# Two-layer diffusion backbone on 8 cores: one pair more of scores ahead in layer 0's latent attention, and layer 1's fillers laid out anew

## Chip, cores, metric

The kernel runs on the 8 cores of one Trainium2 chip as one program. Each core works on its own share of the tokens, and no data passes between cores. The metric is the device time of the slowest core, in microseconds (us).

## What is computed

Two layers of a backbone run over context tokens and over noisy latent tokens, with shared weights.

```
layer(x, cond):
    sh1, sc1, g1, sh2, sc2, g2 = split(silu(cond) @ mod_w + mod_b)
    h = rms_norm(x) * (1 + sc1) + sh1
    layer 0: mixed = [conv_31_taps(glu(h)), diff_attention(h)] @ w_out
    layer 1: mixed = attention_with_sink(h) @ w_out      (a window of 128 for latents)
    x = x + g1 * rms_norm(mixed)
    h = rms_norm(x) * (1 + sc2) + sh2
    x = x + g2 * rms_norm((silu(h @ w_gate) * (h @ w_up)) @ w_down)
```

Layer 0's latents attend to all 1024 latents of their sample and 256 cached context tokens. Outputs are x of both kinds and the context's keys and values of both layers.

## The kernel before

Each core holds three groups of 512 token columns, x in fp32 with 1024 channels as 8 chunks of 128 partitions: g = 0 and 1 are context (two sequences of 256 each), g = 2 is a window of 512 latents. TensorE (PE) multiplies 128x128 weight tiles with 128x512 activations into eight PSUM banks of 128x512 fp32. ScalarE (ACT) does exponentials, SiLU, squares and copies out of PSUM; VectorE (DVE) does scaling, adding, rotary embedding and the division of the attention outputs; GpSimd (POOL) only issues the weight transfers, in a fixed list, into a ring in SBUF; SP issues the other transfers. Each piece of the list waits until the pieces whose ring space it takes are used.

The five programs (`pe_program`, `act_program`, `dve_program`, `pool_program`, `sp_program`) are written out by hand in the same order. Each engine executes its own strictly in order. Work that should fill a stage is a generator, and `pull(filler, n)` takes n units of it at that place on each engine. Semaphores carry "ready" and "free" events; `bank(key, pool)` takes the next bank of a pool in rotation and waits until its last holder is freed.

**Layer 0's latent attention** (`s0_scores`, `s0_taps`, `s0_out`, and the loop `for u in range(80)`) has 80 steps: 8 blocks n (4 heads, two halves of the queries) of 10 steps r each. A pair of steps has one `s0_scores` (L695, 4 matmuls into two banks of pool (0, 1, 2)); ACT turns each bank into probabilities (`expo`, L1016, one per step), and `s0_out` (L727, 4 matmuls a step) multiplies them with the values into banks 4 and 5, which DVE frees in `heads_apart` (L1502 to L1510) at the next block's r = 0. Between them stand 124 matmuls of the convolution (`s0_taps`, L708, bank 3), ten `mod_piece` (L422) and seven `turned` (L439), both in bank 6, and two norms of the context (`norms`: squares on ACT, L976; sums on PE, L402; `added` on DVE, L1436 and L1438; `scaled`, L1420). Scores run one pair ahead of the steps that use them.

**Layer 1's attentions** of the context are `attn1(0)` and `attn1(1)`: 16 pairs of steps i each. A pair has `scores1` (L826), two exponentials, `turned` (L439, banks (4,)), and two `out1` (L843); DVE has `heads_out` (L1529 to L1535) and `pair_in` (L1539, a copy of the transposed heads into h). The fillers are: `fs`, the second half of the latents' FFN of layer 0 (`ffn_window`: 22 units of gate or up, 8 matmuls each, L407; 8 units of down, 11 matmuls, L506; one last); `ns`, the 22 units of the norm ("f", 0, 2) -> ("a", 1, 2) behind it; `out_a`, the output projection of g = 0 (L469, one bank, (5,)); `ps`, the 14 units of the latents' q, k and v (`proj1(2)`, L407 and L413, banks (5, 6, 7), with the rotary embedding: `swap` on PE, L430, `roped` on DVE, L1545 to L1551). They are laid out by the step number i in three loops that stand alike in the PE, ACT and DVE programs. Then the latents' own attention `attn_s1` follows.

In such a norm, unit 0 is the root on ACT (L983, L987), units 1 to 8 add one chunk each to x on DVE, units 2 to 9 square it on ACT, units 4 to 11 sum on PE, unit 12 is the second root, units 13 to 20 scale on DVE, and 14 to 21 shift on ACT (L994).

## Time and profile before

| what | value |
|---|---|
| median of 3 runs | 1324.88 us (1324.28 to 1325.11) |
| the profiled execution's own time | 1323.48 us |
| its span on the slowest core (3) | 1321.8 us |
| spans of the cores | 1312.3 to 1321.8 us |
| PE busy | 1161.8 us, 88% |
| DVE busy | 541.8 us, 41% |
| ACT busy | 590.4 us, 45% |
| POOL busy (issuing transfers) | 94.6 us, 7% |
| share of PE in the chain that ended last | 71% |

The span runs from the first to the last instruction; the execution's own time has 1.7 us around it. A share is an average over stages with different limits, so a stage is read by itself: its stretch of the trace gives the busy time of each engine and the TensorE clock that was granted, and the table of waits says which engine stood still and what ended it. A granted clock of 1.00 is 2.4 GHz, 0.50 is 1.2 GHz.

### The profile page before, as it was taken

Reading aid. Unit: us, or ns where it says so; the run is one execution under the profiler, and the core shown is the slowest. Engines: PE = TensorE matmul, PEld = TensorE weight load, DVE = VectorE, ACT = ScalarE, POOL = GpSimd, SP = SyncE. Lnnn points to the kernel's source line nnn. Section 1 sums busy time; section 2 is a strip of 40 time slices with the busy share of each in tenths; the row PEclk is TensorE's granted clock in tenths of the full one; section 3 lists DMA queues with packets and bytes.
Section 4 is the critical chain, followed back from the end, with each engine's and each line's share of the span. In section 5 each row is a group of like instructions: output and inputs, shape, how many; then the busy total and the mean of one; then the engine's idle time right before and its main releaser. Section 6 shows DMA issues by size and latency. Waiting matters only on the chain.

```text
span 1321.8 us, 21428 instructions; the slowest of 8 cores (1312.3 to 1321.8 us)
## 1 busy us (share of the span) xinstructions
PE 1161.8 (88%) x7570; PEld 581.9 (44%) x7570; DVE 541.8 (41%) x1128; ACT 590.4 (45%) x1135; POOL 94.6 (7%) x178
## 2 busy tenths in 40 slices
PE   1689889898878999999999999767879899999995
PEld 0233444344444444444444444324445455555543
DVE  1225676734665252021356013546774411012248
ACT  2345566356566643211355358455676412211132
POOL 1000001000000000000011011001000000000100
PEclk9689889998799999999999999879879999999998
DMA  9856986546564634352486678625203163335233
GB/s 179 167 158 149 191 150 104 87 65 99 101 105 80 109 58 81 64 96 40 71 138 103 128 136 140 116 49 90 54 1 64 24 100 60 64 64 98 44 69 135
DMA packets 37863, 126.65 MB, mean 96 GB/s; under 512 B 7680, under 2 KB 10880, under 8 KB 31360
## 3 DMA queue, kind: packets, MB, share of 16 engines
q0 software_dynamic: 27104, 103.43, 47.4%
q1 hardware_dynamic: 10656, 21.85, 4.9%
q8 instruction: 64, 1.05, 0.3%
q14 instruction: 39, 0.32, 0.1%
HBM read 217.16 MB, written 11.53 MB: 173 GB/s over the span
## 4 chain that ended last, share of the span: by engine, by line
PE 71%; DVE 10%; ACT 7%; issue 6%; DMA 6%; DVEq 0%; ACTq 0%; SPq 0%; POOLq 0%
PE ps L407 36%; PE ps L506 15%; PE ps L469 5%; PE ps L413 3%; DVE s_tdve L1436 2%; PE ps L402 2%; PE ps L708 2%; DMA s_ring<-modw 2%; PE ps L607 1%; DMA s_x<-xp 1%; DVE s_x L1438 1%; PE ps L422 1%; PE ps L727 1%; ACT s_m L1016 1%; DMA s_gnt<-gn 1%
## 5 line engine op out<-in xcount | busy, mean ns | idle before, releaser
L407 PE MATMUL ps<-s_h,s_ring 128*128 128x512 bf16 (+1 forms) x2736 | 569.8, 367 | 20.1 <-ACT s_h L994 7.3
L407 PEld LDWEIGHTS ps<-s_h,s_ring 128*128 128x128 bf16 x2736 | 267.8, 99 | 305.9 <-issue 40.1
L1610 DVE TENSOR_TENSOR s_r<-s_tact,ps 128x512 bf16<-128x512 f32 (+1 forms) x114 | 72.4, 636 | 363.5 <-PE ps L407 335.9
L506 PE MATMUL ps<-s_r,s_ring 128*128 128x512 bf16 (+1 forms) x912 | 185.4, 358 | 0.5 <-DVE s_m L1610 0.5
L1109 ACT ACTIVATE s_tact<-ps 128x512 f32<-128x512 f32 (+1 forms) x132 | 73.7, 559 | 231.5 <-PE ps L407 231.3
L998 ACT ACTIVATE s_m<-ps 128x512 f32<-128x512 f32 (+2 forms) x128 | 70.5, 551 | 148.8 <-PE ps L506 74.5
L506 PEld LDWEIGHTS ps<-s_r,s_ring 128*128 128x128 bf16 x912 | 89.0, 98 | 89.4 <-issue 1.2
L976 ACT ACTIVATE s_sqr<-s_m 128x512 bf16<-128x512 f32 (+1 forms) x104 | 60.6, 594 | 70.2 <-DVE s_m L1618 63.1
L469 PE MATMUL ps<-s_h,s_ring 128*128 128x512 bf16 (+1 forms) x384 | 86.6, 372 | 5.2 <-ACT s_m L998 3.2
L402 PE MATMUL ps<-s_sqr,s_ones 128*128 128x512 bf16 (+1 forms) x200 | 70.2, 388 | 23.8 <-ACT s_sqr L976 22.7
L1016 ACT ACTIVATE s_m<-ps 128x512 bf16<-128x512 f32 x112 | 61.7, 596 | 50.6 <-PE ps L695 33.4
L1436 DVE SCALAR_TENSOR_TENSOR s_tdve<-s_m,s_mpar,s_rstd 128x512 f32<-128x512 f32 (+1 forms) x96 | 67.3, 701 | 36.4 <-ACT s_rstd L987 36.4
L976 ACT ACTIVATE s_sqr<-s_x 128x512 bf16<-128x512 f32 (+1 forms) x96 | 56.5, 608 | 54.1 <-DVE s_x L1438 37.1
L1420 DVE SCALAR_TENSOR_TENSOR s_tdve<-s_x,s_mpar,s_rstd 128x512 f32<-128x512 f32 (+1 forms) x88 | 60.6, 722 | 31.1 <-ACT s_rstd L987 19.0
L1966 POOL DMA_DIRECT2D s_ring<-w_gu x66 | 34.9, 530 | 444.2 <-PE ps L407 208.1
L1438 DVE TENSOR_TENSOR s_x<-s_x,s_tdve 128x512 f32<-128x512 f32 (+1 forms) x96 | 62.2, 648 | 10.0
L1016 ACT ACTIVATE s_r<-ps 128x512 bf16<-128x512 f32 (+1 forms) x112 | 56.1, 565 | 18.8 <-PE ps L826 17.8
L469 PEld LDWEIGHTS ps<-s_h,s_ring 128*128 128x128 bf16 x384 | 37.3, 101 | 47.8 <-issue 13.3
L1618 DVE TENSOR_TENSOR s_m<-s_m,ps 128x512 f32<-128x512 f32 (+1 forms) x48 | 30.7, 642 | 55.6 <-PE ps L506 54.0
L422 PE MATMUL ps<-s_sc,s_ring 128*128 128x2 bf16 x768 | 23.2, 164 | 33.1 <-DMA s_ring<-modw 18.7
L994 ACT ACTIVATE s_h<-s_tdve,s_mpar 128x512 bf16<-128x512 f32 (+1 forms) x64 | 42.5, 690 | 8.0 <-DVE s_tdve L1420 7.7
L402 PEld LDWEIGHTS ps<-s_sqr,s_ones 128*128 128x128 bf16 x200 | 19.6, 99 | 54.9 <-issue 39.5
(134 smaller groups left out, 1036.4 us busy)
## 6 DMA issues: line engine op xcount, KB each, us to landing
s_ring<-w_gu POOLq DMA_DIRECT2D x66, 512.0 KB, 7.1
s_ring<-modw POOLq DMA_DIRECT2D x24, 1024.0 KB, 10.6
s_ring<-w_down POOLq DMA_DIRECT2D x48, 352.0 KB, 5.7
s_ring<-w_in POOLq DMA_DIRECT2D x10, 1024.0 KB, 10.6
s_ring<-w_out POOLq DMA_DIRECT2D x8, 1024.0 KB, 10.0
s_x<-xp SPq DMA_DIRECT2D x2, 2048.0 KB, 21.3
s_ring<-w_q POOLq DMA_DIRECT2D x4, 1024.0 KB, 10.1
yT<-s_x SPq DMA_DIRECT2D x16, 256.0 KB, 2.0
```

What stands on the lines that cost most here:

```text
L402: e.matmul(bk[:, 0:W], ones_t[:, :], SQ[(key, "sq", c)][:, 0:W], start=c == 0, stop=c == 7).then_inc(*PE_DONE.mark(*ev))
L407: m = e.matmul(out, wv[:, k, c0:c0 + 128], h[:, k, s0:s0 + W], start=k == 0, stop=k == 7)
L469: m = e.matmul(bk[:, 0:W], wv[:, k, (c % 4) * 128:(c % 4 + 1) * 128], hT[:, g, k, 0:W], start=k == 0, stop=k == 7)
L506: m = e.matmul(bk[:, 0:W], wv[:, j, :], hid(l, j, g, W), start=j == 0, stop=j == JH - 1)
L976: e.activation(out=buf[:, 0:W], in_=src, func=AF.Square, bias=0.0, scale=1.0).then_inc(*ACT_DONE.mark((key, "sq", c)))
L998: e.activation(out=out, in_=src, func=AF.Copy, bias=0.0, scale=1.0).then_inc(*ACT_DONE.mark(*marks, ("free", ev)))
L1016: e.activation(out=p[:, 0:W], in_=PS[key][:, 0:W], func=AF.Exp, bias=0.0, scale=0.125).then_inc(*ACT_DONE.mark(pkey, ("free", key)))
L1109: e.activation(out=t[:, 0:W], in_=PS[key][:, 0:W], func=AF.Silu, bias=0.0, scale=1.0).then_inc(*ACT_DONE.mark(key + ("silu",), ("free", key)))
L1420: e.scalar_tensor_tensor(t[:, 0:W], x, par(l, n, c, g), RS[(key, "rstd")][:, 0:W], ALU.mult, ALU.mult).then_inc(*DVE_DONE.mark((key, "t", ...
L1436: e.scalar_tensor_tensor(t[:, 0:W], M[:, g, c, 0:W], par(l, 2 if kind == "m" else 5, c, g), RS[(key, "rstd")][:, 0:W], ALU.mult, ALU.mult) ...
L1438: e.tensor_tensor(xT[:, g, c, x0:x0 + W], xT[:, g, c, x0:x0 + W], t[:, 0:W], ALU.add).then_inc(*DVE_DONE.mark(("x", key, c), ("free", (key ...
L1610: e.tensor_tensor(hid(l, j, g, W), TA[ks][:, 0:W], PS[ku][:, 0:W], ALU.mult).then_inc(*DVE_DONE.mark(("hid", l, g, j), ("free", ku), ("fre ...
```

## The change

It has three parts.

1. Layer 0's latent attention: the scores take their banks in rotation from four, `S0_BANKS` (0, 1, 2, 3), which the `mod_piece` and `turned` of the loop now share; the taps of the convolution go to bank 6. PE issues scores two pairs ahead, ACT's exponentials run three steps ahead instead of two.
2. Layer 1: in `attn1(0)` `fs` is pulled once in every one of the 32 steps, and `ns` not at all. In `attn1(1)` all of `ns` is pulled in steps 0 to 14, `out_a` from step 0 as before, and `na` and `ps` start at step 15 instead of 12, with `ps` in four of five steps. The same loop stands in the programs of PE, ACT and DVE.
3. Two kinds of work change engines: the eight adds of x in the norm ("f", 0, 2) go from DVE to POOL, behind the issue of piece ("q", 1, 0, 1) in its list, and `pair_in` of `attn1(1)` goes from DVE to ACT.

```diff
@@ -259,6 +259,7 @@
     DVE_DONE = signal("dve_done")
+    POOL_DONE = signal("pool_done")
     FIRST = signal("first_landed")
@@ -375,6 +376,8 @@
     NORM_UNITS = 22
+    POOL_ADDS = ("f", 0, 2)
+    S0_BANKS = (0, 1, 2, 3)
     SHIFT_DVE = (("b", 0, 0), ("b", 0, 1))
@@ -685,7 +688,7 @@
             h, qh = divmod(n, 2)
-            bs = [bank(("SS", 2 * v + j), (0, 1, 2)) for j in range(2)]
+            bs = [bank(("SS", 2 * v + j), S0_BANKS) for j in range(2)]
             w.wait_ge(*ready(("qS", h, "roped")))
@@ -698,7 +701,7 @@
             for c in range(4):
-                bk = bank(("conv", 2, c), (3,))
+                bk = bank(("conv", 2, c), (6,))
                 w.wait_ge(*ready(("zm", c)))
@@ -735,19 +738,20 @@
         pull(out_b, 2)
+        s0_scores(1)
         pull(na, 1)
         pull(nb, 1)
         for u in range(80):
-            if u % 2 == 0 and u + 2 < 80:
-                s0_scores(u // 2 + 1)
+            if u % 2 == 0 and u + 4 < 80:
+                s0_scores(u // 2 + 2)
             if u in S0_MODS:
-                mod_piece(1, S0_MODS.index(u), (6,))
+                mod_piece(1, S0_MODS.index(u), S0_BANKS)
             r = u % 10
             pull(taps, 6 if r == 0 else 2 if r <= 5 and (u // 10) % 2 == 0 else 2 if r <= 4 else 1 if r == 5 else 0)
             pull(both, S0_NORMS[u])
             s0_out(u)
             if r == 6 and u >= 10:
-                turned(("O", 2, u // 10 - 1), (6,))
+                turned(("O", 2, u // 10 - 1), S0_BANKS)
         pull(both, 2 * NORM_UNITS)
@@ -905,20 +909,16 @@
         for i, _ in enumerate(attn1(0)):
-            if i < 22:
-                pull(fs, 1 if i % 3 else 2)
-            else:
-                pull(fs, 1 if i == 22 else 0)
-                pull(ns, 1)
+            pull(fs, 1)
         na = norms(("m", 1, 0), ("b", 1, 0), 0, 512, (6,))
         nb = norms(("m", 1, 1), ("b", 1, 1), 1, 512, (6,))
         for i, _ in enumerate(attn1(1)):
-            if i < 12:
-                pull(ns, 1)
+            if i < 15:
+                pull(ns, 1 if i % 2 else 2)
                 pull(out_a, 1)
             else:
-                pull(na, 1 if i == 12 else 0)
-                pull(ps, 1 if i % 3 else 0)
+                pull(na, 1 if i == 15 else 0)
+                pull(ps, 0 if i % 5 == 4 else 1)
         ns = norms(("m", 1, 2), ("b", 1, 2), 2, 256, (6,))
@@ -1239,12 +1239,13 @@
         pull(out_b, 2)
+        expo(("SS", 2), ("PS", 2), PP0, 512)
         pull(na, 1)
         pull(nb, 1)
         for u in range(80):
             n, r = divmod(u, 10)
-            if u + 2 < 80:
-                expo(("SS", u + 2), ("PS", u + 2), PP0, 512)
+            if u + 3 < 80:
+                expo(("SS", u + 3), ("PS", u + 3), PP0, 512)
             pull(both, S0_NORMS[u])
@@ -1320,6 +1321,12 @@
 
+        def pair_in(n):
+            s, c = divmod(n, 8)
+            key = ("O", 1, 1, n)
+            w.wait_ge(*ready((key, "T")))
+            e.activation(out=hT[:, 1, c, s * 256:(s + 1) * 256], in_=PS[(key, "T")][:, 0:256], func=AF.Copy, bias=0.0, scale=1.0).then_inc(*ACT_DONE.mark(("free", (key, "T")), *([("mix", 1, 1, c)] if s == 1 else [])))
+
         def attn1(g):
@@ -1327,7 +1334,11 @@
                 yield
-                yield
+                if g == 1 and n >= 3:
+                    pair_in(n - 3)
+                yield
+            for n in (13, 14, 15) if g == 1 else ():
+                pair_in(n)
 
...
@@ -1434,6 +1441,8 @@
             e.scalar_tensor_tensor(t[:, 0:W], M[:, g, c, 0:W], par(l, 2 if kind == "m" else 5, c, g), RS[(key, "rstd")][:, 0:W], ALU.mult, ALU.mult).then_inc(*DVE_DONE.mark((key, "t", c), *([("free", (key, "rstd"))] if c == 7 else [])))
+            if key == POOL_ADDS:
+                return
             w.wait_ge(*ready((key, "t", c)))
@@ -1831,6 +1840,8 @@
         def pair_in(g, n):
+            if g == 1:
+                return
             s, c = divmod(n, 8)
...
@@ -1964,6 +1971,10 @@
             e.dma_start(out=ring[:, start:start + n], in_=src).then_inc(*LANDED[i % NSEM].mark16(("landed", tag)))
+            if tag == ("q", 1, 0, 1):
+                for c in range(8):
+                    w.wait_ge(*ready((POOL_ADDS, "t", c)))
+                    e.tensor_tensor(xT[:, 2, c, :], xT[:, 2, c, :], TD[(POOL_ADDS, "t", c)], ALU.add).then_inc(*POOL_DONE.mark(("x", POOL_ADDS, c), ("free", (POOL_ADDS, "t", c))))
 
```

The two `...` stand for the same three loops in the ACT and DVE programs.

PE at the start of layer 0's loop, before (L469 is the end of `mixed_out`, L402 sums, L695 scores, L708 taps, L727 `s0_out`):

```order
L469 MATMUL ps<-s_h,s_ring 128x512 x8
L402 MATMUL ps<-s_sqr,s_ones 128x512 x3
L695 MATMUL ps<-s_r 128x256 x4
L708 MATMUL ps<-s_r,s_diag 128x512 x6
L727 MATMUL ps<-s_r,s_m 128x129 x4
L708 MATMUL ps<-s_r,s_diag 128x512 x2
L727 MATMUL ps<-s_r,s_m 128x129 x4
```

and with the change (the same code at L472, L405, L698, L711, L730):

```order
L472 MATMUL ps<-s_h,s_ring 128x512 x8
L405 MATMUL ps<-s_sqr,s_ones 128x512 x3
L698 MATMUL ps<-s_r 128x256 x8
L711 MATMUL ps<-s_r,s_diag 128x512 x6
L730 MATMUL ps<-s_r,s_m 128x129 x4
L711 MATMUL ps<-s_r,s_diag 128x512 x2
L730 MATMUL ps<-s_r,s_m 128x129 x4
```

One more pair of scores stands ahead of the first taps; from there on each pair of scores stands where it stood, and now makes the scores that are used one pair later.

PE at the start of `attn1(0)`, before (L826 scores, L407 gate and up of the latents' FFN, L843 `out1`, L439 `turned`):

```order
L826 MATMUL ps<-s_r 128x256 x8
L407 MATMUL ps<-s_h,s_ring 128x512 x24
L843 MATMUL ps<-s_r 128x65 x8
L826 MATMUL ps<-s_r 128x256 x4
L407 MATMUL ps<-s_h,s_ring 128x512 x24
L843 MATMUL ps<-s_r 128x65 x8
L826 MATMUL ps<-s_r 128x256 x4
```

and with the change (L830, L410, L847, L442):

```order
L830 MATMUL ps<-s_r 128x256 x8
L410 MATMUL ps<-s_h,s_ring 128x512 x16
L847 MATMUL ps<-s_r 128x65 x8
L830 MATMUL ps<-s_r 128x256 x4
L410 MATMUL ps<-s_h,s_ring 128x512 x16
L847 MATMUL ps<-s_r 128x65 x8
L830 MATMUL ps<-s_r 128x256 x4
```

The 24 FFN matmuls of a pair have become 16. At the end of `attn1(0)`, before, the sums of `ns` (L402) are all that stands between a pair's scores and its outputs:

```order
L402 MATMUL ps<-s_sqr,s_ones 128x512 x3
L439 MATMUL ps<-s_identb,s_ob 128x128 x2
L843 MATMUL ps<-s_r 128x65 x8
L826 MATMUL ps<-s_r 128x256 x4
L439 MATMUL ps<-s_identb,s_ob 128x128 x2
L843 MATMUL ps<-s_r 128x65 x8
L826 MATMUL ps<-s_r 128x256 x4
L402 MATMUL ps<-s_sqr,s_ones 128x512 x2
L439 MATMUL ps<-s_identb,s_ob 128x128 x2
L843 MATMUL ps<-s_r 128x65 x8
```

and with the change, where FFN matmuls (L509) reach to the last pair but one (L405 are here the sums of the FFN's own norm):

```order
L442 MATMUL ps<-s_identb,s_ob 128x128 x2
L847 MATMUL ps<-s_r 128x65 x8
L830 MATMUL ps<-s_r 128x256 x4
L509 MATMUL ps<-s_r,s_ring 128x512 x2
L509 MATMUL ps<-s_m,s_ring 128x512 x9
L405 MATMUL ps<-s_sqr,s_ones 128x512
L509 MATMUL ps<-s_r,s_ring 128x512 x2
L509 MATMUL ps<-s_m,s_ring 128x512 x9
L405 MATMUL ps<-s_sqr,s_ones 128x512
L442 MATMUL ps<-s_identb,s_ob 128x128 x2
```

POOL in the change, at the place of the adds:

```order
L1973 DMA s_ring<-w_down 128x1408 x8
L1973 DMA s_ring<-w_out 128x4096 x2
L1973 DMA s_ring<-w_q 128x4096
L1977 TENSOR_TENSOR s_x<-s_x,s_tdve 128x512 x8
L1973 DMA s_ring<-w_q 128x4096
L1973 DMA s_ring<-w_kv 128x2048 x2
L1966 DMA s_r<-mask 128x768
L1967 DMA s_m<-ck1T 128x2x256
L1969 DMA s_m<-cv 128x4x64 x2
```

The adds stand between the first and the second `w_q` piece of the latents, and so ahead of every later transfer of POOL's list.

## Rows read from the trace of the kernel before

**Rows 1.** Stretches: busy per engine (instructions), granted clock, DMA share, GB/s.

```profile
303.90:416.50 112.60, 91.89 (x966) 50.48 (x965) 69.02 (x144) 70.97 (x164) 6.34 (x12) 0.88 0.61 103
```

**Rows 2.** Waits of PE, 303 to 418 us: total, times, longest.

```profile
PE ps L695 <- ACT s_m L1016: 9.0, 14, 1.7
PE ps L727 <- ACT s_m L1016: 5.2, 6, 1.8
PE ps L727 <- DVE s_m L1510: 3.8, 2, 2.4
```

**Rows 3.** Waits of ACT, 303 to 418 us.

```profile
ACT s_m L1016 <- PE ps L695: 33.4, 14, 5.2
```

**Rows 4.** Stretches of 2 us around one fall of the clock.

```profile
320.00:322.00 2.00, 0.29 (x4) 0.11 (x2) 1.86 (x3) 1.11 (x2) 0.00 (x0) 1.00 0.98 176
...
324.00:326.00 2.00, 2.00 (x6) 0.65 (x5) 1.96 (x7) 1.60 (x3) 0.00 (x0) 0.51 0.06 12
```

**Rows 5.** Groups by line and form: busy, mean ns, idle before.

```profile
L1436 DVE SCALAR_TENSOR_TENSOR s_tdve<-s_m,s_mpar,s_rstd 128x512 f32<-128x512 f32 x80 | 59.6, 745 | 36.0 <-ACT s_rstd L987 36.0
...
L1438 DVE TENSOR_TENSOR s_x<-s_x,s_tdve 128x512 f32<-128x512 f32 x80 | 55.4, 692 | 8.3
...
L1539 DVE CAST s_h<-ps 128x256 bf16<-128x256 f32 x40 | 16.8, 419 | 13.6 <-PE ps L439 13.6
```

**Rows 6.** Stretches of layer 1: the two attentions and what follows.

```profile
777.00:846.10 69.10, 67.27 (x429) 32.08 (x429) 23.17 (x60) 44.62 (x59) 8.75 (x17) 1.00 0.78 136
846.10:870.90 24.80, 11.01 (x85) 4.92 (x83) 17.66 (x42) 11.65 (x21) 0.23 (x1) 0.57 0.53 102
870.90:894.70 23.80, 20.53 (x126) 8.95 (x124) 6.40 (x17) 15.45 (x29) 0.80 (x2) 0.94 0.25 45
894.70:899.20 4.50, 2.37 (x32) 1.37 (x30) 4.08 (x13) 4.50 (x9) 3.50 (x6) 1.00 0.51 76
899.20:938.30 39.10, 27.48 (x261) 17.93 (x258) 25.28 (x76) 16.25 (x35) 1.61 (x3) 0.91 0.61 98
```

**Rows 7.** Timeline of ACT, first attention: start, duration, instruction.

```profile
790.91 1.28 ACT L1016 ACT_TABLE_LOAD   x1 [0.40 <-PE ps L826]
...
794.61 0.60 ACT L1109 ACTIVATE s_tact<-ps 128x512 f32<-128x512 f32 x1
795.22 1.28 ACT L1016 ACT_TABLE_LOAD   x1
```

**Rows 8.** Timeline of PE, ends of the first and of the second attention.

```profile
842.72 0.59 PE L506 MATMUL ps<-s_r,s_ring 128*128 128x512 bf16 x2
...
845.10 0.38 PE L402 MATMUL ps<-s_sqr,s_ones 128*128 128x512 bf16 x1
...
864.46 0.65 PE L843 MATMUL ps<-s_r 128*128 128x65 bf16 x8
...
896.74 0.39 PE L826 MATMUL ps<-s_r 64*128 64x256 bf16 x4 [0.24 <-ACT s_r L1016]
...
898.93 0.39 PE L826 MATMUL ps<-s_r 64*128 64x256 bf16 x4 [0.98 <-ACT s_r L1016]
```

**Rows 9.** Waits of PE, 899 to 938 us.

```profile
PE ps L430 <- DVE s_tdve L1545: 6.9, 8, 1.2
```

**Rows 10.** Timeline of DVE, latents' projections.

```profile
905.06 0.41 DVE L1545 TENSOR_TENSOR s_tdve<-ps,s_m 128x256 f32<-128x256 f32 x1
...
906.97 0.42 DVE L1545 TENSOR_TENSOR s_tdve<-ps,s_m 128x256 f32<-128x256 f32 x1
...
910.11 0.41 DVE L1545 TENSOR_TENSOR s_tdve<-ps,s_m 128x256 f32<-128x256 f32 x1
```

**Rows 11.** Timeline of POOL around the place of the adds.

```profile
845.80 0.53 POOL L1966 DMA_DIRECT2D s_ring<-w_q  x1 [2.06 <-PE ps L843]
883.53 0.53 POOL L1966 DMA_DIRECT2D s_ring<-w_q  x1 [37.20 <-PE ps L843]
```

**Rows 12.** Timeline of POOL, start of the program.

```profile
0.49 0.10 POOL L114 MEMSET const-float32-0.0<- 128x1 f32 x1 [0.49 <-issue]
```

More of the change, by code:

```diff
@@ L1349, in act_program @@
         for i, _ in enumerate(attn1(0)):
-            if i < 22:
-                pull(fs, 1 if i % 3 else 2)
-            else:
-                pull(fs, 1 if i == 22 else 0)
-                pull(ns, 1)
+            pull(fs, 1)
         na = norms(("m", 1, 0), ("b", 1, 0), 0, 512)
@@ L1357, in act_program @@
         for i, _ in enumerate(attn1(1)):
-            if i < 12:
-                pull(ns, 1)
+            if i < 15:
+                pull(ns, 1 if i % 2 else 2)
                 pull(out_a, 1)
             else:
-                pull(na, 1 if i == 12 else 0)
-                pull(ps, 1 if i % 3 else 0)
+                pull(na, 1 if i == 15 else 0)
+                pull(ps, 0 if i % 5 == 4 else 1)
         ns = norms(("m", 1, 2), ("b", 1, 2), 2, 256)
@@ L1884, in dve_program @@
         for i, _ in enumerate(attn1(1)):
-            if i < 12:
-                pull(ns, 1)
+            if i < 15:
+                pull(ns, 1 if i % 2 else 2)
                 pull(out_a, 1)
             else:
-                if i == 12:
+                if i == 15:
                     e.memset(v1[2][:, :, :, 64:66], 1.0).then_inc(*DVE_DONE.mark(("vones1", 2)))
                     w.wait_ge(*ready(("rope", 1)))
-                pull(na, 1 if i == 12 else 0)
-                pull(ps, 1 if i % 3 else 0)
+                pull(na, 1 if i == 15 else 0)
+                pull(ps, 0 if i % 5 == 4 else 1)
         ns = norms(("m", 1, 2), ("b", 1, 2), 2, 256)
```

6 lines of the change are left out of this document (1 added, 5 removed).

## The prediction

> **What bounds the kernel now.** I read the stretches first, then in each stretch the waits of PE, then the timelines of the engines that PE waits for.
>
> Layer 0's latent attention lasts 112.6 us. PE is busy for 91.9 of them, ACT for 71.0, DVE for 69.0 [rows 1]. PE stands still 9.0 us at the scores and 5.2 us at the outputs until an exponential is done, and 3.8 us until DVE has freed the output banks [rows 2]. In the same stretch ACT stands still 33.4 us until scores are there [rows 3]. So neither is short of time: each waits for the other, because scores are only one pair ahead. There is a second loss. The granted clock is 0.88 on average [rows 1], and each fall comes some 4 us after PE stood still: with 0.29 us of work in 2 us at 320, the clock is 0.51 at 324 [rows 4]. Measured against 1.00, 0.12 x 112.6 = 13.5 us of clock are missing, and a busy PE counts them as busy.
>
> Layer 1's first attention has its fillers unevenly spread. Up to 846.1 PE is 97% busy at clock 1.00; in the next 24.8 us, without FFN units, it has 11.0 us of work at clock 0.57 [rows 6]. PE waits there for squares and divisions, behind the norm's scaling and adding, which take DVE 745 and 692 ns a chunk [rows 5]. In the second attention the latents' projections go at the pace of a loop between DVE and PE: 6.9 us of waits of `swap` for the rotary cosine product [rows 9].
>
> **Layer 0, part by part.** The matmuls, exponentials and vector instructions are the same; only banks and order change. PE needs of ACT, at the start of step u = 2v, the exponential 2v before and 2v+1 now, but ACT can begin it a pair of PE steps, on average 2.8 us (112.6/40), earlier. The longest wait was 1.8 us [rows 2], so most should go. Against it: each of the ten `mod_piece` and seven `turned` now takes a place in the rotation of score banks, and the next scores then need an exponential that is one step younger. At the `turned` of r = 6 this falls in the steps without taps, where ACT lags most. I take two thirds of 14.2 us as gone: 9.5. What is late next is DVE: with PE earlier at r = 0, `heads_apart` (3.8 us in two waits now) shows at most of the seven block ends; I charge 0.3 us each, 2.0. Fewer standstills also mean fewer falls of the clock; I take a third of its 13.5 us, less what PE would then wait again: 4.0. Layer 0: 9.5 - 2.0 + 4.0 = **11.5 us**. Its bounds are 2 (tight places decide, DVE takes the rest) and 18 (all 14.2 and 4 of clock).
>
> **Layer 1, stretch by stretch.**
> - `attn1(0)`: before 777.0 to 865.1, the end of the last outputs [rows 8], 88.1 us. Now 11 pairs have two gate or up units. ACT needs for such a pair two table loads, two exponentials, a SiLU: 790.91 to 795.22, 4.31 us [rows 7]. PE needs no more: 11 down matmuls run from 842.72 to 845.10, 0.216 us each [rows 8], so a gate or up unit of 8 is 1.73, and a down unit with its sum 2.6. The 69.1 us to 846.1 [rows 6] held an opening of 2.1 (777.0 to the first FFN matmul), 22 x 1.73, three downs at 2.4 and five at 2.6, which leaves 8.8 for eleven attentions, 0.8 each; a pair is 4.26, and ACT sets the pace by a hair: 11 x 4.31 = 47.4. Four pairs have two downs: 4 x 6.0 = 24.0. With the opening 2.1 and the last pair 1.9 the sum is 75.4: gain 12.7. ACT makes about six more table loads than before; that cost is in the 4.31.
> - Between the attentions: 865.1 to 870.9, 5.8 us at half clock with DVE busy on the norm. At full clock and with DVE free, the chain outputs, division, transpose, copy, scores, exponential takes some 3.6, my estimate: gain 2.2.
> - Steps 0 to 7 of `attn1(1)`: 23.8 us before [rows 6]. Now also 3 units of `ns` a pair. PE: two projections at 1.73 + 0.22, attention 0.8, three sums 0.65, 5.4 us. ACT: two exponentials, five squares, two copies, 4.6 us. I take 5.6 a pair and 1.2 to start: 23.6, gain 0.2.
> - Steps 8 to 14: before, steps 8 to 11 took 4.5 us [rows 6], the pairs at a pace of 2.2 [rows 8]. Now seven steps without matmuls to fill them, while ACT does root, eight shifts, six exponentials and three or four `pair_in`: about 3.5 us a pair, 12.5 us. Loss 8.0.
> - From step 15 on: before, 39.1 us [rows 6]. A rotary unit took DVE 1.91 us (905.06 to 906.97), and with a pair's division and copy between 3.14 (910.11) [rows 10]. The copy (CAST, 0.42) [rows 5] goes to ACT, which has room, so a pair adds 0.8. Eight units at 1.91, two of double width at 2.8, seven pairs, start 1.5: 28.0; then three value units with two pairs 5.0, and the end 1.5: 34.5. Gain 4.6.
> - Clock: it is likely to fall in steps 8 to 14 as it did after 846, and PE's work of the next stretch is then at 0.50 for some 4 us, partly behind DVE: loss 1.5.
>
> Layer 1: 12.7 + 2.2 + 0.2 - 8.0 + 4.6 - 1.5 = **10.2 us**. Its bounds are 0 and 15: the least certain term is the 12.5 us of steps 8 to 14.
>
> **The adds on POOL** have no row. POOL's only computing instructions are constants of one column in 0.10 us [rows 12]; that is the far lower end. DVE takes 0.69 us for the same add [rows 5], the nearest row, and I take 0.7 to 1.8. The upper end is the room in POOL's list: 37.2 us between the two `w_q` pieces [rows 11], 4.6 us for each of eight. Three chunks are due in 5.6 us, so up to 1.8 us each costs nothing. The list behind them is not late: the next `w_q` has to wait for the fourth projection in any case, and the adds end some 5 us after that, 20 us ahead of its use.
>
> The Trainium skill (SBUF — State Buffer, on the two sides of the memory and the shared port pair) says that a GpSimd instruction and a VectorE instruction with two SBUF inputs exclude each other for their whole length; GPSIMD Engine Reference (Performance versus the Vector engine) puts a two-input operation at about twice VectorE's time, an estimate of 1.4 us here. By both, a chunk would take 0.75 + 1.4 = 2.15 us, eight 17.2 where 15 are there, and the sum would be 2.2 us worse. No row before shows the two engines computing together.
>
> **Sum.** 11.5 + 10.2 = 21.7 us off the profiled execution's 1323.5: 1301.8, in round numbers 1302. The median of the three runs is 1.4 us above that execution, so against it this is 1.6%. The kernel's own measurement tells 0.2% (2.6 us) from no change.
>
> **Rivals.**
> - *Only layer 1 gains* (1323.5 - 10.2 = 1313.3). The shared rotation puts its 17 extra holders just where ACT lags, and DVE's 69.0 us, with diagonals, heads and norm crowded into some blocks, take over. For it: both waits on DVE are already 1.4 and 2.4 us. Against: 33.4 us in which ACT had nothing to do.
> - *Only layer 0 gains* (1323.5 - 11.5 = 1312.0). The norm packed into 15 steps makes ACT late for the projection's single bank, the empty steps take 18 us instead of 12.5, and the clock falls for the projections. For it: the stretch after 846 had the same shape. Against: it was 25 us of little work, now 12.
> - *Both at once*: about 1322, no change.
> - *Slower: POOL's adds.* One mechanism: eight adds in sequence, in steps 1 to 5 of `attn1(1)`, on which ACT's squares wait, and behind ACT the exponentials and the copies of the projection. With p us each the delay is 8p - 15; it eats the whole 21.7 at p = 4.6, and at p = 6, with port exclusion and a slow start of a first computing instruction, the time is 1302 + 33 = 1335. Nothing in the profile speaks for it but that no row excludes it. What the Trainium skill says in SBUF — State Buffer of the shared port pair would push this way; no run here shows by how much.
>
> **Chances.** Forecast 0.62; only layer 1, 0.14; only layer 0, 0.11; both fail, 0.06; slower by the adds or by a transfer behind them, 0.07. Faster by over 0.2%: 0.87. Within 0.2%: 0.06. Slower: 0.07. The forecast's own range is 1292 to 1310 (layer 0 up to 18, layer 1 up to 15, both low ends not at once). The range for 8 in 10 reaches to the rivals with one layer: 1291 to 1315.
>
> **What would show it.** In the profile of the change: the latent attention near 101 us with waits of PE for exponentials near 5 us and granted clock over 0.9; waits for L1519 (DVE's freeing) above 3.8 us; `attn1(0)` near 76 us with pairs of 4.3; no stretch below 50% PE before its end; steps 8 to 14 of `attn1(1)` with little PE work for about 12 us and a fall of the clock; POOL's adds between 0.7 and 1.8 us; the projections at 2.7 us a pair with one unit. It is wrong if PE's waits for exponentials stay above 10 us, if the empty steps last over 18 us, or if ACT waits for POOL.

## The result: 0.5% slower, and the profile after

The changed kernel takes 1331.32 us in the median of six runs, the kernel before 1324.95 beside it: a ratio of 1.0050, interval 1.0034 to 1.0066. I had forecast 1302. The profiled execution took 1328.98 us, with a span of 1327.4 on core 3, the slowest as before. One of the six runs, 1426.32 us, had the cores of one die at a lower granted clock, and the ratio leaves such runs out.

Cores differ by up to 10 us in a run, so stages are compared as means over the eight cores of each profile. "Latent" is layer 0's latent attention (first scores to last outputs), "behind" the FFN and projections up to layer 1's attentions, "attn1" both of those, "attn_s" the latents' own.

| stage, us | before | change | forecast of the difference |
|---|---|---|---|
| up to the latent attention | 302.1 | 303.4 | 0 |
| latent | 110.6 | 115.5 | -11.5 |
| behind | 359.9 | 363.2 | 0 |
| attn1 | 161.8 | 157.1 | -10.2 |
| attn_s | 49.2 | 51.0 | 0 |
| rest | 334.1 | 333.2 | 0 |

**Layer 0.** The stretch of the latent attention on core 3, as [rows 1] showed it before (busy time and instructions of PE, its loads, DVE, ACT, POOL, then clock, DMA share, GB/s):

```profile
307.10:421.20 114.10, 88.60 (x965) 49.37 (x965) 69.30 (x143) 71.28 (x162) 6.33 (x12) 0.90 0.58 104
```

The work is the same; PE is idle for 25.5 us of 114.1 where it was 20.7 of 112.6, and on this core the higher clock, 0.90 for 0.88, gives a part back. Over all cores nothing comes back: in their mean PE is idle for 25.5 us where it was 20.9, and the clock is 0.880 where it was 0.895. The waits of PE, 303 to 425 us, against [rows 2]:

```profile
PE ps L698 <- ACT s_m L1016: 15.4, 17, 3.0
PE ps L730 <- DVE s_m L1519: 5.3, 3, 2.3
PE ps L405 <- ACT s_sqr L976: 2.2, 1, 2.2
PE ps L711 <- ACT s_tact L983: 2.1, 1, 2.1
```

The wait for exponentials at the outputs (5.2 us) is gone, and the one at the scores has grown from 9.0 to 15.4. In the mean of the eight cores (303 to 420 us) PE's waits for exponentials went from 13.8 to 14.9 us, those for DVE's freeing from 4.0 to 5.2, and the 2.2 us of the taps (L711) are new: together 4.5 of the 4.9 us that the stage lost. So the loss itself is made of small terms, and the larger question is why the waits for exponentials did not fall. The waits of ACT in the same stretch, against [rows 3]:

```profile
ACT s_m L1016 <- PE ps L730: 32.3, 20, 3.8
ACT s_sqr L976 <- DVE s_x L1447: 6.6, 10, 1.5
...
ACT s_m L1016 <- PE ps L698: 1.4, 1, 1.4
```

This is the line to see. ACT was idle as long as before, but for another releaser: not for scores (L698, now 1.4 us) but for PE's outputs (L730), 20 times. An exponential needs nothing of the outputs except the buffer that it writes.

The waits of DVE there, which I had not looked at in the profile of before:

```profile
DVE s_tdve L1436 <- ACT s_rstd L987: 31.7, 1, 31.7
DVE s_mpar L1443 <- PE ps L422: 25.5, 10, 6.8
DVE s_ob L1518 <- ACT s_ss L1029: 10.7, 5, 4.5
```

That is the kernel before (the first wait lies ahead of the norm's start). DVE stands 25.5 us, in ten waits, at the addition of a bias to eight columns of a modulation piece, until PE has made the piece; in the changed kernel 23.3 us (in the mean of the cores, 303 to 420 us, 23.5 and 24.9). The norm's scalings and adds, diagonals and the division of heads are queued behind it.

**Behind it.** Core 3, the same two stretches, of before and then of the change:

```profile
425.00:465.00 40.00, 39.60 (x185) 17.78 (x184) 15.64 (x25) 25.00 (x39) 4.04 (x8) 1.00 0.54 93
665.00:705.00 40.00, 36.98 (x172) 16.55 (x170) 24.31 (x37) 25.58 (x38) 5.29 (x10) 1.00 0.80 133
```

```profile
425.00:465.00 40.00, 40.00 (x181) 17.91 (x180) 11.50 (x18) 25.39 (x44) 3.70 (x7) 0.96 0.48 79
665.00:705.00 40.00, 37.17 (x164) 16.23 (x162) 21.69 (x32) 22.89 (x34) 5.29 (x10) 0.96 0.81 136
```

The clock is 0.96 where it was 1.00: 2 x 0.04 x 40 = 3.2 us, and this core takes 3.0 us longer there. In the mean of the cores PE's busy time for the same matmuls behind the latent attention rose from 353.6 to 356.7 us and its idle time by 0.2, so the 3.3 us are the clock's. A standstill of 2.2 us at the norm's sum (L405, L402 before) lies in the second stretch of either kernel.

**Layer 1.** Stretches of the second attention on core 3 (steps 0 to 7, 8 to 14, 15 on), against [rows 6]:

```profile
864.30:891.40 27.10, 22.10 (x129) 9.43 (x126) 9.69 (x17) 17.60 (x33) 12.46 (x9) 0.92 0.32 63
891.40:906.00 14.60, 5.95 (x57) 3.27 (x55) 8.41 (x21) 11.66 (x24) 3.77 (x6) 0.65 0.90 159
906.00:943.10 37.10, 28.22 (x240) 17.38 (x238) 19.78 (x57) 18.03 (x43) 2.14 (x4) 0.86 0.41 74
```

Read from the timeline of this core at the steps' ends: first attention 75.1 us to the end of its last outputs (forecast 75.4), transition 4.2 (3.6), steps 0 to 7 27.1 (23.6), steps 8 to 14 14.6 (12.5), step 15 on 37.1 (34.5, and 1.5 for the clock). The adds on POOL (the first line of a group gives shortest, median and longest in ns) and, beside them, the scalings on DVE:

```profile
L1977 POOL TENSOR_TENSOR s_x<-s_x,s_tdve x8: 1257/1636/1711, 867.9 to 883.4; 128x512 f32<-128x512 f32 x8
...
  ACT s_sqr L976: 3.7, 4
L1443 DVE SCALAR_TENSOR_TENSOR s_tdve<-s_m,s_mpar,s_rstd x8: 743/747/1755, 867.0 to 880.6; 128x512 f32<-128x512 f32 x8
```

Three scalings and the three adds behind them, in steps 2 and 3:

```profile
872.03 3.08 DVE L1443 SCALAR_TENSOR_TENSOR s_tdve<-s_m,s_mpar,s_rstd 128x512 f32<-128x512 f32 x3
872.92 4.54 POOL L1977 TENSOR_TENSOR s_x<-s_x,s_tdve 128x512 f32<-128x512 f32 x3 [2.15 <-DVE s_tdve L1443]
```

They take 5.4 us from the first scaling to the last add, 1.8 a chunk. ACT's squares wait 3.7 us for POOL, and PE's next projections wait 5.0 us, in four waits, for ACT's copies (L998), which stand behind the squares. In attn_s PE's waits are as before (6.8 against 7.4 us); the clock on core 3 is 0.77 where it was 0.85.

### The profile page after: what moved, and what is told of

Same layout as the page of the kernel before. It is cut to its first block, busy times and chain, and to the rows that moved or that the text cites. A ratio compares the mean times of both kernels' runs of the same rounds, so it can differ in the third digit from the quotient of the medians.

```text
span 1327.4 us, 21395 instructions; the slowest of 8 cores (1316.9 to 1327.4 us)
## 1 busy us (share of the span) xinstructions
PE 1163.1 (88%) x7570; PEld 582.0 (44%) x7570; DVE 533.4 (40%) x1104; ACT 605.6 (46%) x1157; POOL 106.5 (8%) x186
## 4 chain that ended last, share of the span: by engine, by line
PE 71%; ACT 9%; DVE 9%; issue 6%; DMA 4%; POOL 0%; DVEq 0%; ACTq 0%; POOLq 0%
PE ps L410 37%; PE ps L509 15%; PE ps L472 5%; PE ps L416 3%; DMA s_ring<-w_in 2%; PE ps L405 2%; DVE s_tdve L1443 2%; DMA s_ring<-modw 2%; PE ps L711 1%; PE ps L610 1%; DVE s_x L1447 1%; ACT L1109 1%; ACT s_r L1016 1%; PE ps L425 1%; ACT s_m L1016 1%
## 5 line engine op out<-in xcount | busy, mean ns | idle before, releaser
L410 PE MATMUL ps<-s_h,s_ring 128*128 128x512 bf16 (+1 forms) x2736 | 575.4, 369 | 22.6 <-DMA s_ring<-w_in 10.2
L410 PEld LDWEIGHTS ps<-s_h,s_ring 128*128 128x128 bf16 x2736 | 269.2, 99 | 311.8 <-issue 47.6
L509 PE MATMUL ps<-s_r,s_ring 128*128 128x512 bf16 (+1 forms) x912 | 185.4, 358 | 1.8 <-DVE s_m L1619 1.8
L998 ACT ACTIVATE s_m<-ps 128x512 f32<-128x512 f32 (+2 forms) x128 | 70.6, 552 | 144.6 <-PE ps L509 74.4
L509 PEld LDWEIGHTS ps<-s_r,s_ring 128*128 128x128 bf16 x912 | 88.9, 98 | 90.7 <-issue 2.7
L472 PE MATMUL ps<-s_h,s_ring 128*128 128x512 bf16 (+1 forms) x384 | 88.0, 377 | 6.5 <-ACT s_m L998 5.0
L405 PE MATMUL ps<-s_sqr,s_ones 128*128 128x512 bf16 (+1 forms) x200 | 67.9, 379 | 19.3 <-ACT s_sqr L976 18.0
L1447 DVE TENSOR_TENSOR s_x<-s_x,s_tdve 128x512 f32<-128x512 f32 (+1 forms) x88 | 56.7, 644 | 9.2
L472 PEld LDWEIGHTS ps<-s_h,s_ring 128*128 128x128 bf16 x384 | 37.6, 101 | 50.1 <-issue 15.6
L711 PE MATMUL ps<-s_r,s_diag 128*128 128x512 bf16 x124 | 40.9, 437 | 2.1 <-ACT s_tact L983 2.1
## 6 DMA issues: line engine op xcount, KB each, us to landing
s_ring<-modw POOLq DMA_DIRECT2D x24, 1024.0 KB, 10.2
s_ring<-w_q POOLq DMA_DIRECT2D x4, 1024.0 KB, 10.8
```

The lines of the kernel that those rows point to most:

```text
L405: e.matmul(bk[:, 0:W], ones_t[:, :], SQ[(key, "sq", c)][:, 0:W], start=c == 0, stop=c == 7).then_inc(*PE_DONE.mark(*ev))
L410: m = e.matmul(out, wv[:, k, c0:c0 + 128], h[:, k, s0:s0 + W], start=k == 0, stop=k == 7)
L472: m = e.matmul(bk[:, 0:W], wv[:, k, (c % 4) * 128:(c % 4 + 1) * 128], hT[:, g, k, 0:W], start=k == 0, stop=k == 7)
L509: m = e.matmul(bk[:, 0:W], wv[:, j, :], hid(l, j, g, W), start=j == 0, stop=j == JH - 1)
L998: e.activation(out=out, in_=src, func=AF.Copy, bias=0.0, scale=1.0).then_inc(*ACT_DONE.mark(*marks, ("free", ev)))
L1447: e.tensor_tensor(xT[:, g, c, x0:x0 + W], xT[:, g, c, x0:x0 + W], t[:, 0:W], ALU.add).then_inc(*DVE_DONE.mark(("x", key, c), ("free", (key ...
```

## Experiments

Theories for layer 0: **B**, the probability buffers bound the lead; **C**, modulation pieces and transposes in the rotation of score banks; **D**, exponentials behind squares in ACT's queue; **E/F**, DVE's stand at the modulation pieces. All results, stage means of eight cores, and ratios to the kernel before:

| kernel | latent | behind | attn1 | ratio (interval) |
|---|---|---|---|---|
| before | 110.6 | 359.9 | 161.8 | 1 |
| change | 115.5 | 363.2 | 157.1 | 1.0050 (1.0034 to 1.0066) |
| e1_layer0 | 114.8 | 363.2 | 162.4 | 1.0069 (1.0052 to 1.0086) |
| e2_layer1 | 110.0 | 360.1 | 158.1 | 0.9983 (0.9959 to 1.0006) |
| e3_six_p | 113.7 | 360.3 | 157.3 | 1.0003 (0.9992 to 1.0015) |
| e7_pairs | 111.8 | 360.7 | 157.4 | 1.0010 (0.9989 to 1.0031) |
| e8_apart | 112.1 | 360.6 | 157.1 | 0.9996 (0.9984 to 1.0008) |
| e10_dve_late | 106.5 | 361.8 | 157.8 | 0.9967 (0.9953 to 0.9982) |
| e13_four_p_late | 111.6 | 362.1 | 157.9 | 1.0008 (0.9991 to 1.0026) |
| e21_six_p_late | 104.2 | 360.2 | 158.0 | 0.9929 (0.9914 to 0.9945) |
| e12_before_late | 105.6 | 360.1 | 162.6 | 0.9965 (0.9948 to 0.9982) |
| e4_dve_adds | 115.1 | 363.1 | 154.4 | 1.0011 (0.9997 to 1.0025) |
| e5_dve_pair | 116.5 | 363.1 | 157.3 | 1.0043 (1.0028 to 1.0059) |
| e11_both | 103.8 | 362.0 | 154.2 | 0.9916 (0.9885 to 0.9947) |
| e15_spread | 103.9 | 362.1 | 153.8 | 0.9923 (0.9893 to 0.9953) |
| e16_three_banks | 105.1 | 359.9 | 154.7 | 0.9926 (0.9910 to 0.9943) |
| e17_start | 100.9 | 361.6 | 154.5 | 0.9906 (0.9882 to 0.9931) |
| e18_pair_first | 103.5 | 362.1 | 151.7 | 0.9904 (0.9887 to 0.9920) |
| e22_three_all | 104.5 | 359.9 | 151.6 | 0.9900 (0.9875 to 0.9925) |
| e19_all | 101.0 | 361.6 | 151.0 | 0.9882 (0.9866 to 0.9899) |

### The parts alone

`e1_layer0` is before with the layer-0 part of the diff, `e2_layer1` the change without it.

> The kernel before with the layer-0 part of the change alone. Theory A (the loss is made in layer 0 itself: 115.5 us for the latent attention where it was 110.6, and 3.3 us more in the FFN behind it): stage near 115, the whole 6 to 9 us slower than before, about 1332. Rival (the two parts only add their losses to a slow start or to the clock in the changed kernel): stage within 1.5 us of 110.6, time within 2.6 us of before.

> The change without its layer-0 part. From the stages of the changed kernel: layer 1's attentions 4.7 us shorter, the latents' own second attention 1.8 longer, the rest 0.9 shorter: 3.8 us faster than before, about 1321. Rival (what layer 1 gains is given back through the clock in every setting): within 2.6 us of before.

Both as expected: the layer-0 part costs 0.7%, latent +4.2 and behind +3.3; the layer-1 part gives 0.17%, which its interval doesn't quite tell from nothing (its profiled execution took 1339 us, so its stages are the least certain of the table). The loss is made in layer 0.

### Probability buffers, and the order of the exponentials

```diff
+    PPS = Rotation([msb[:, 4096 + i * 512:4608 + i * 512] for i in (0, 1, 2, 3, 6, 7)])
-                expo(("SS", u + 3), ("PS", u + 3), PP0, 512)
+                expo(("SS", u + 3), ("PS", u + 3), PPS, 512)
```

> The change, with six buffers for the probabilities of layer 0's latent attention instead of four, and nothing else. Theory B (the fourth score bank was useless since an exponential three steps ahead needs the probability buffer that the outputs of the step before last still read): ACT's waits for outputs (32.3 us) turn into waits for scores, the latent attention falls from 115.5 to 101 to 107 us, the time to 1317 to 1323. Rival C (the shared rotation of score banks, with the pieces of the modulation and the transposes in it, demands a younger exponential) and rival D (exponentials queue behind the squares of the norm, which wait for DVE): 113 to 116 us, time unchanged at 1331.

`e7_pairs` issues exponentials u + 4 and u + 5 at even u:

> The same with six probability buffers, and the exponentials issued in pairs on even steps, four and five steps ahead, as the scores come. Theory B, with the order of ACT's queue as a second limit: 1 to 4 us faster than with six buffers alone. Rival D (the norm's squares stand ahead of the exponentials in ACT's queue): as that one or slower, since two exponentials now wait behind one square.

Six buffers gave 1.8 us of stage, not 9 to 14, and pairs 1.9 more, of which the time shows nothing (1.0010 against 1.0003). The sign of theory B was right, its size wrong. A larger part of what six buffers gave to the time lies behind the stage: 360.3 us where the change has 363.2, with the clock at 1.00 again. In the kernel with pairs PE hardly waits for exponentials any more, and still stands nearly as long (22.4 us in the mean of the cores, 25.5 in the change). Waits of PE, core 2:

```profile
PE ps L731 <- DVE s_m L1521: 9.1, 5, 3.7
PE ps L699 <- ACT s_h L1035: 6.0, 4, 2.6
...
PE ps L699 <- ACT s_m L1017: 0.8, 4, 0.3
```

L1521 is the division of the heads, L1035 the copy of a transposed head out of a score bank. And the timeline of DVE there, ahead of the modulation piece of step 20:

```profile
316.08 0.69 DVE L1449 TENSOR_TENSOR s_x<-s_x,s_tdve 128x512 f32<-128x512 f32 x1
320.80 0.17 DVE L1454 TENSOR_TENSOR s_mpar<-ps,s_modbt 128x8 f32<-128x8 f32 x1 [4.02 <-PE ps L426]
320.88 0.74 DVE L1445 SCALAR_TENSOR_TENSOR s_tdve<-s_m,s_mpar,s_rstd 128x512 f32<-128x512 f32 x1
```

Four microseconds of nothing, and then thirteen instructions without a pause up to the division at 330.31, which PE awaits.

### Banks apart, and DVE's order

```diff
+    S0_APART = lambda u: S0_BANKS if 5 <= u <= 17 or 41 <= u <= 53 else (7,)
-                mod_piece(1, S0_MODS.index(u), S0_BANKS)
+                mod_piece(1, S0_MODS.index(u), S0_APART(u))
-                turned(("O", 2, u // 10 - 1), S0_BANKS)
+                turned(("O", 2, u // 10 - 1), S0_APART(u))
```

> The change with six probability buffers, exponentials in pairs, and the modulation pieces and the transposes of layer 0's latent attention in bank 7 wherever the norm's sums don't hold it (12 of the 17). In the kernel with the shared rotation PE waited 7.0 us at scores until ACT had copied a transposed head out of its bank. Theory C (those 17 holders cost the score banks their lead): waits at scores for that copy fall from 7.0 us to 1 to 3, the latent attention from 111.8 us to 107 to 109, the time 3 to 5 us lower than with the shared rotation. Rival E (DVE, late with the division of the heads, takes all of it): waits for DVE rise from 8.7 us by as much, stage 111 to 112.

The rival held: on the slowest core of each the waits for the copy fell from 6.0 to 4.2 us only, those for DVE rose from 9.1 to 11.5, and the stage stayed at 112.1. Then DVE's order, here and, with nothing else, in the kernel before:

```diff
+    S0_MODS_IN = (3, 11, 23, 24, 35, 41, 50, 54, 65, 73)
-            if u in S0_MODS:
-                mod_piece(1, S0_MODS.index(u))
...
             pull(both, S0_NORMS[u])
             if r == 4 and n:
                 heads_normed(("O", 2, n - 1))
+            if u in S0_MODS_IN:
+                mod_piece(1, S0_MODS_IN.index(u))
```

> The same, and DVE adds the bias to six of the ten modulation pieces one to three steps later, so that it does not stand still for PE's matmuls (4.0 us idle ahead of the piece of step 20) with norm units queued behind. Theory E: PE's waits for DVE's division of the heads fall from about 9 us to 3 to 5, the stage by 3 to 5 us against the run without it. Rival (the division is late since five norm units and a diagonal are always queued ahead of it): waits for DVE within 1.5 us of the run without it.

> The kernel before, three score banks and two steps of lead as they were, with the later modulation pieces on DVE alone. Theory F (the lead was never what was short: DVE's stand at the pieces pushes squares, exponentials and the division back): most of the 9 us between the change and the best order come from here, stage 105 to 108 us where it was 110.6. Rival (without the longer lead PE waits for exponentials anyway, 9.0 us before): stage within 1.5 us of 110.6.

The edit does two things: five of the ten pieces (not six) come one to three steps later, and all ten stand behind the norm units and the division of their step. The stage fell by 5.6 us in the one and by 5.0 in the other. In the kernel before DVE's wait at the pieces, in ten parts 25.5 us, is now:

```profile
DVE s_mpar L1445 <- PE ps L424: 2.3, 3, 1.3
```

and PE's waits for exponentials went from 13.8 to 11.4 us in the mean of the cores though their lead was not touched. DVE is not less idle for it: it now waits 27.3 us (9.3 before, means of the cores) for the root of a head's norm (L1031, on ACT), a wait that stands behind the norm units of its step and not ahead of them. PE's waits for DVE's division in `e10_dve_late` fell from 11.5 to 7.9 us, not to the 3 to 5 expected: theory E's direction, and in part its rival, since norm units are still queued ahead of the division.

### The buffers again, under the mended order

`e13_four_p_late` has the change's four buffers and u + 3, `e21_six_p_late` differs from it by `PPS` alone.

> The change with modulation pieces and transposes apart from the scores where they can be, and the later pieces on DVE, but four probability buffers and exponentials three steps ahead as the change has them. Theory B (the buffers bound the lead): PE's waits for exponentials stay above 8 us and the stage is 3 to 6 us above the 106.5 of the same kernel with six buffers and pairs. Rival (the buffers never mattered, only DVE's order): stage 105.5 to 108.

> The kernel with the later modulation pieces on DVE, pieces and transposes apart, exponentials three steps ahead, and four probability buffers, now with six buffers as its one edit. With four buffers its latent attention takes 111.6 us, with three score banks, two steps of lead and the same order on DVE 105.6. Theory B (ACT's exponential three steps ahead waits for the outputs of the step before, 24 waits, and PE's scores for that exponential, 11 waits, in a loop): 106 to 108 us, ACT's waits for outputs gone. Rival (the pairs were what helped in the kernel with six buffers, 106.5): 110 to 112 us.

The first, in its waits of ACT:

```profile
ACT s_m L1018 <- PE ps L732: 34.9, 24, 4.0
```

The second:

```profile
ACT s_m L1019 <- PE ps L701: 27.2, 14, 4.9
ACT s_sqr L979 <- DVE s_x L1450: 5.2, 4, 1.8
```

The waits for outputs (L732) are gone, and the stage falls by 7.4 us, from 111.6 to 104.2. So theory B holds, shown by one edit; the same edit was worth 1.8 us under DVE's old order (and with the pieces in the score banks, whose place alone changed nothing in `e8_apart`). And `e13_four_p_late` against `e12_before_late`, both with that order, is what the change's layer-0 edit costs with four buffers: 6.0 us. `e21_six_p_late` without pairs is also 2.3 us below `e10_dve_late` with them. That is not theory D as it stood: with pairs PE waits 0.2 us for exponentials (6.3 without, means of the cores), but 4.2 us for ACT's copies of turned heads (none without) and 8.0 for DVE (5.3 without). With those copies first on ACT, `e11_both` below has pairs and 103.8 us, so most of what the pairs cost was in the copies; theory D by itself is not shown.

### Layer 1: POOL's adds and the pair's copy

```diff
-    POOL_ADDS = ("f", 0, 2)
+    POOL_ADDS = None
```

> The change with the eight adds on DVE again instead of POOL. In the changed kernel a POOL add takes 1.5 us and steps 0 to 7 of the second attention 27.1 us where I had 23.6. Theory (POOL's adds are the longest link of the chain of a pair: scaling, add, square, and three of them are 4.5 us in sequence): with DVE's 0.69 us an add, steps 0 to 7 take 23 to 25 us and the whole is 2 to 4 us faster than the change. Rival (DVE is the bound there: heads, three scalings, copies): DVE's extra 5.5 us are added, 28 to 32 us, and the whole is 1 to 4 us slower.

Faster than the change by 0.4% (1.0011 against 1.0050), 2.7 us of it in attn1: DVE's 0.69 us an add in a queue that had room beat POOL's 1.5 in the mean. Where the 2.7 us lie is not what was expected. From the ends of each pair's outputs in PE's timelines, second attention, means of eight cores in us:

| kernel | steps 0 and 1 | 2 to 7 | 8 to 13 | from 14 on |
|---|---|---|---|---|
| change | 6.6 | 20.4 | 13.1 | 37.7 |
| e4_dve_adds | 7.5 | 18.5 | 13.0 | 36.3 |
| e5_dve_pair | 7.5 | 20.4 | 9.7 | 40.7 |
| e11_both | 7.5 | 18.5 | 13.0 | 36.1 |
| e18_pair_first | 7.5 | 18.5 | 9.7 | 37.0 |
| e15_spread | 4.0 | 16.1 | 14.9 | 39.8 |

The first column begins at the end of the second pair's scores. But for e15_spread the two inner columns agree within 0.6 us from core to core; the outer two differ by up to 3.2 us. So POOL's adds cost 1.9 us in steps 2 to 7, and PE's waits for ACT's copies fell from 5.0 to 3.0 us. Steps 0 to 7 together take 26.0 us with DVE's adds, not 23 to 25; the 1.4 us from step 14 on have no add in them, and their cause is open.

`e5_dve_pair` gives `pair_in` of group 1 back to DVE:

> The change with the copy of the transposed pair on DVE again. In the changed kernel PE waits for ACT's copy after step 15 (2.2, 2.9, 0.9 us). Theory (ACT's copies stand behind exponentials and behind the copies of the projection): waits of PE for them vanish, DVE's units take 0.4 us more each pair, from step 15 on within 1.5 us of the change's 37. Rival (DVE is the bound from step 15 on): 16 x 0.42 = 6.7 us of DVE work, of which at least 4 show.

No difference in attn1 (157.3 against 157.1), but two that cancel: steps 8 to 13 take 9.7 us in place of 13.1 on DVE, and those from 14 on 40.7 in place of 37.7, most of the 4 us that the rival had. There PE waits for DVE's rotary product (906 to 943 us, core 3), in the change and then in this kernel:

```profile
PE ps L433 <- DVE s_tdve L1554: 2.5, 4, 0.8
```

```profile
PE ps L433 <- DVE s_tdve L1550: 5.9, 7, 1.2
```

So DVE's copies are early enough in steps 8 to 13 and in the way behind them, and ACT's the other way round. `e18_pair_first` leaves them on ACT and tries the place in the queue, on the basis of `e11_both` below:

```diff
+                if g == 1 and n >= 3:
+                    pair_in(n - 3)
                 for i in (2 * n + 2, 2 * n + 3) if n + 1 < 16 else ():
                     expo(("S", 1, g, i), ("P", 1, g, i), PP1, 512)
                 yield
-                if g == 1 and n >= 3:
-                    pair_in(n - 3)
                 yield
```

> The fastest kernel so far, and in layer 1's second attention ACT copies the transposed pair ahead of the pair's exponentials, not behind them and a norm step. PE waits 8.0 us there for these copies in three waits before step 8 or so. Theory H (the copy queued behind squares that wait for DVE is what is left of the loss): these waits fall below 3 us and the attentions take 149 to 152 us where they took 154.2. Rival (the chain of a pair, from outputs over division, transpose and copy, is late whatever ACT's order): waits of 5 us or more, within 1.5 us of 154.2.

151.7, 2.5 us less than `e11_both`, with steps 8 to 13 at 9.7 us in place of 13.0; of PE's waits at these copies (8.0 us on the slowest core, 5.9 in the mean) this is left:

```profile
PE ps L445 <- ACT s_h L1332: 2.9, 1, 2.9
```

### Put together

`e11_both` is `e10_dve_late` with DVE's adds and, on ACT:

```diff
+            if r == 7 and n:
+                s0_in(n - 1)
             pull(both, S0_NORMS[u])
...
-            if r == 7 and n:
-                s0_in(n - 1)
```

> The kernel with the later modulation pieces on DVE, and two edits more: the eight adds on DVE instead of POOL, and ACT copies a transposed head out of its bank ahead of the norm unit of its step, not behind it. Two waits of PE at scores for that copy (1.60 and 2.64 us) are in the trace without the edit, and ACT had a square ahead of it that waited for DVE. Theory: these 4.2 us go, latent attention 102 to 104 us (106.5 without), layer 1's attentions 154.4 as with DVE's adds alone (157.8 without), together 1312 to 1317, 0.6 to 0.9% faster than before. Rival (DVE's division takes over again): stage 105 to 107, time 1316 to 1319.

As expected: 2.7 us less in the latent attention, 0.84% faster than before. `e15_spread` adds one edit:

```diff
-                pull(out_a, 1)
+                pull(out_a, 2 if i == 14 else 1 - i % 2)
```

> The kernel with both edits above, and in layer 1's second attention the eight projections of group a one to two yields instead of one to each, so that they last until the latents' norm ends and no stretch is left without them. Before this edit four pairs with two projections took 27.1 us and the three and a half behind them 14.6. Theory (PE had nothing to do in the second stretch, and ACT the same in sum): 7.5 pairs at about 4.5 us, 34 us in place of 41.7, less what the chain of norm units gives no faster: 3 to 7 us less than without the edit, and less fall of the clock in the projections. Rival (the chain of scaling, add and square sets the pace of these pairs whatever PE does): within 1.5 us of it.

The rival in its number: 153.8 against 154.2. Steps 0 to 7 got 5.9 us shorter and those behind them 5.6 us longer, and PE's waits for squares (858 to 906 us) rose from 0.5 to 3.9 us in the mean of the cores: the chain of scaling, add and square is what it waits for when fewer projections stand between.

`e16_three_banks` has layer 0 of before with only the two edits of order:

> Layer 0 as before (three score banks, four probability buffers, two steps of lead) with the two edits of order (modulation pieces later on DVE, head copies first on ACT), and layer 1 as changed with DVE's adds: the fastest kernel so far without its four banks, six buffers and pairs. Theory F (the lead brings nothing of its own once the orders are mended): latent attention 103 to 105.5 us against 103.8, time within 2.6 us of 1315. Rival (bank and buffers bring the rest, since the kernel before with DVE's order alone still waits 10.9 us for exponentials): stage 106 or more, time 1318 or more.

Theory F: 0.9926 against 0.9916. With both orders mended, the four banks with six buffers and pairs bring 1.3 us in their stage and lose 2.1 behind it.

`e17_start` changes the banks of two sums and, as a second edit, puts the root of group a first on ACT:

```diff
-        out_a, out_b = mixed_out(0, 0, (0, 1, 2, 3, 4, 5), (7,)), mixed_out(0, 1, (0, 1, 2, 3, 4, 5), (6,))
+        out_a, out_b = mixed_out(0, 0, (0, 1, 2, 3, 4, 5), (6,)), mixed_out(0, 1, (0, 1, 2, 3, 4, 5), (7,))
```

> The fastest kernel so far, with the sums of the two groups in each other's banks (group a's in 6, group b's in 7) and group a's root ahead of the first exponentials on ACT. PE stands 2.6 us at its start for the taps' bank, which holds group b's sums until ACT's root. Theory G: the 2.6 us go (stage 101 to 102.5 where it was 103.8), time 1.5 to 3 us lower. Rival (the first exponentials are later by the root's 1.2 us and take it back): stage within 0.7 us of 103.8.

Stage 103.8 to 100.9 (the time, 1315.0 to 1313.7 us, moved by less than its interval): the 2.1 to 2.6 us that PE stood at L711 belong to the change, which put the taps into bank 6, held by those sums. The last two:

> Both edits together. Where both theories hold: 1315 less 2 less 4, 1307 to 1311. Where neither: 1313 to 1317.

> Layer 0 with three banks, four buffers, two steps of lead, with the mended orders of DVE and ACT, and layer 1 as in the fastest kernel (DVE's adds, the pair's copy first). If the longer lead is worth what its stage says and is given back in the FFN behind it (362.0 against 359.9 us): 1310.5 to 1313, 1 to 3 us above the 1309.6 of the fastest. Rival (the FFN's 2 us are chance of the clock in single profiles): 1313 to 1315.

The parts add. `e19_all` is the fastest kernel run, 1309.59 us in the median, 1.2% under before and, by the two ratios, 1.7% under the change, in stages 9.6 us less in the latent attention and 10.8 in attn1 than before. `e22_three_all`, with none of the banks and buffers, is at 0.9900, and the intervals of the two overlap; `e18_pair_first`, which has these and else differs in the banks of pieces and taps alone, is at 0.9904. So once the orders are mended, the longer lead, six buffers and pairs together bring nothing that the time shows. Layer 0 with six buffers and exponentials three ahead, in place of pairs, was not tried in `e19_all`.

## Why the prediction was wrong

- **"Two thirds of 14.2 us as gone: 9.5."** The failed step. I counted what PE needs of ACT (one exponential more) against when ACT can begin (a pair of steps earlier), and left out what else an exponential needs: a buffer. The exponential of step u + 3 takes that of u - 1, which the outputs of u - 1 free, so ACT could start no earlier relative to PE's outputs, while the scores of a step now asked for a younger exponential. A lead of two steps became a demand without a lead; measured +1.2 us on core 3 (+1.1 in the mean of the cores) where I had -9.5, and with six buffers under a mended order the stage loses 7.4 us.
- **"Neither is short of time: each waits for the other, because scores are only one pair ahead."** The reading under that step. Three queues were in the loop; the third, DVE, stood 25.5 us at ten additions of eight columns. I had DVE's busy time and not its waits. Reordering these alone gives 5.0 us on the kernel before, and the order as it was hid what buffers are worth (1.8 against 7.4 us).
- **DVE +2.0 us** at the divisions: measured +1.5, from 3.8 to 5.3. **A start wait** for the taps' bank, 2.1 us (2.2 in the mean), was not in the sum, a term at nothing without a reason: I followed the taps' bank through the loop and not back to its holder before it.
- **Clock of layer 0 -4.0:** this too did not come. On core 3 it was 0.90 against 0.88 in the stage, worth about 2 us; in the mean of the cores it fell from 0.895 to 0.880. Fewer standstills were its condition, and there were more. Behind the stage another 3.3 us were lost by it.
- **Layer 1, -10.2:** measured -4.7 in the attentions. `attn1(0)` and the transition came within 0.6 us. Steps 2 to 7 took 20.4 us where "5.6 a pair" makes 16.8. One step in it was "up to 1.8 us each costs nothing". POOL's 1.5 us lay inside my 0.7 to 1.8, and three chunks were through in 5.4 us, inside my 5.6; but a square waits for each add, and the exponentials and PE's copy stand behind the squares, so three adds of a pair are a latency and not only a load. With DVE's adds the three pairs take 18.5 us. The other 1.7 us, 6.2 a pair for 5.6, are left, and their cause is open. The second step was "the copy goes to ACT, which has room": it has, but the copy stood behind squares that wait for the norm. With it first, steps 8 to 13 take 9.7 us for 13.1. With both, layer 1 gives 10.1 us (151.7 for 161.8); that this is nearly my 10.2 is luck, since the pairs of steps 2 to 7 are still longer than forecast and those behind them shorter.
- **attn_s +1.8** came with every kernel that has the layer-1 part, with a lower clock and no more waiting. Its cause stays open.
- **Rivals.** Only "layer 1 gains" had the right sign for the layers, and not layer 0's loss. The rival on the slower side had POOL as its cause; POOL costs about 0.4%, without which the change would still be no faster than before. I had no rival in which more lead makes layer 0 worse. Of my three signs of being wrong two came: waits for exponentials of 15.4 us (above 10), and ACT waiting for POOL, 3.7 us. The empty steps took 14.6 us and not over 18.

The Trainium skill (SBUF — State Buffer, on the two separate sides and the shared port pair) had it that a GpSimd operation and a VectorE operation with two SBUF inputs shut each other out for their whole length. The rows agree: POOL's add is 1.257 us at its shortest and 1.636 in the median, DVE's scaling 0.743 and, beside POOL, up to 1.755. The price that I had given in a sentence by itself, 2.2 us, lies between the 1.9 measured in steps 2 to 7 and the 2.7 of the stage, but by luck: it came from 2.15 us a chunk against 15 us of room, and the rows have 1.8 us a chunk, which should have cost nothing by that sum.
